# Turning the gated activations of an FFN's first chunk on TensorE instead of VectorE

**Profile.** How to read it: one execution, slowest core, us unless ns; L and a number is a source line. 1 busy time by engine, 2 the same in 40 slices (tenths; PEclk the granted TensorE clock), 3 DMA queues, 4 the chain that set the end, 5 groups by cost and what they waited for, 6 DMA issues and landing times.

```text
span 1395.1 us, 20729 instructions
## 1 busy us (share of the span) xinstructions
PE 1363.3 (98%) x6385; PEld 1127.6 (81%) x6385; DVE 1051.4 (75%) x1871; ACT 751.8 (54%) x1293; POOL 121.9 (9%) x184
## 2 busy tenths in 40 slices
PE   8999999999999999999999899999999999999999
PEld 6788878878788877888888787888788898888887
DVE  6888876777888878888767878888767876676664
ACT  6444465666444455444466754444555565565553
POOL 3322200011111000000011100000013000000000
PEclk9999999999999999999999999999999999999999
DMA  8777747314666647656565435666575513555551
GB/s 269 232 216 217 221 134 254 121 46 136 215 199 198 204 134 225 192 185 195 195 197 185 131 123 196 196 196 203 187 226 167 178 65 107 195 183 185 184 185 46
DMA packets 192314, 248.45 MB, mean 178 GB/s; under 512 B 17130, under 2 KB 130038, under 8 KB 192131
## 3 DMA queue, kind: packets, MB, share of 16 engines
q1 hardware_dynamic: 188704, 242.35, 54.2%
q0 software_dynamic: 3440, 5.36, 1.6%
q10 hardware_dynamic: 115, 0.05, 0.0%
HBM read 244.40 MB, written 1.18 MB: 176 GB/s over the span
## 4 chain that ended last, share of the span: by engine, by line
PE 89%; DVE 6%; ACT 2%; issue 2%; DMA 0%; SPq 0%; ACTq 0%; DVEq 0%
PE ps L289 24%; PE ps L291 24%; PE ps L290 24%; PE ps L326 2%; DVE wlo L282 2%; PE ps L316 2%; PE ps L319 2%; DVE qkv L781 1%; PE ps L981 1%; PE ps L416 1%; PE ps L418 1%; PE ps L417 1%; PE ps L341 1%; ACT whi L274 1%; PE ps L1017 1%
## 5 line engine op out<-in xcount | busy, mean ns | idle before, releaser
L282 DVE TENSOR_TENSOR wlo<-raw,whi 128x1024 fp32r<-128x1024 f32 x450 | 543.1, 1224 | 199.8 <-ACT whi L274 197.7
L274 ACT CAST whi<-raw 128x1024 fp32r<-128x1024 f32 x450 | 464.9, 1050 | 309.1 <-PE ps L291 294.3
L289 PE MATMUL ps<-whi,xhi 128*128 128x512 f32 x1188 | 466.4, 393 | 0.3 <-DVE xlo L520 0.3
L291 PE MATMUL ps<-whi,xlo 128*128 128x512 f32 x1188 | 462.6, 389 | 0.0
L290 PE MATMUL ps<-wlo,xhi 128*128 128x512 f32 x1188 | 462.4, 389 | 0.0
L291 PEld LDWEIGHTS ps<-whi,xlo 128*128 128x128 f32 x1188 | 223.0, 188 | 46.6
L289 PEld LDWEIGHTS ps<-whi,xhi 128*128 128x128 f32 x1188 | 223.4, 188 | 45.9 <-issue 0.5
L290 PEld LDWEIGHTS ps<-wlo,xhi 128*128 128x128 f32 x1188 | 223.2, 188 | 45.8
L781 DVE STREAM_TRANSPOSE qkv<-qkv 32x128 f32<-32x128 f32 x640 | 193.6, 303 | 8.8
L289 PE MATMUL ps<-whi,thi 128*128 128x512 f32 x384 | 152.1, 396 | 12.9 <-DVE qkv L765 8.9
L291 PE MATMUL ps<-whi,tlo 128*128 128x512 f32 x384 | 151.0, 393 | 0.0
(11 more groups left out here) (224 smaller groups left out, 1252.3 us busy)
## 6 DMA issues: line engine op xcount, KB each, us to landing
raw<-in_ffn_wg_dram SPq DMA_DIRECT2D x176, 256.0 KB, 3.3
raw<-in_ffn_wu_dram SPq DMA_DIRECT2D x176, 256.0 KB, 4.1
raw<-in_ffn_wd_dram SPq DMA_DIRECT2D x176, 256.0 KB, 2.9
raw<-in_w_ffn_up_dram SPq DMA_DIRECT2D x88, 256.0 KB, 3.6
raw<-in_w_in_dram SPq DMA_DIRECT2D x80, 256.0 KB, 3.4
raw<-in_diff_w_in_dram SPq DMA_DIRECT2D x48, 256.0 KB, 3.3
raw<-in_na_w_in_dram SPq DMA_DIRECT2D x48, 256.0 KB, 3.3
raw<-in_w_ffn_down_dram SPq DMA_DIRECT2D x44, 256.0 KB, 3.1
```

Of the source, the lines that this page charges most:

```text
L274: nc.scalar.copy(whi[:, s], raw[:, s]).then_inc(s_hi, 1)
L282: nc.vector.tensor_tensor(wlo[:, s], raw[:, s], whi[:, s].bitcast(F32), ALU.subtract).then_inc(s_lo, 1)
L289: nc.tensor.matmul(outs[t], ahi[:, c], whi[:, s, i], start=start, stop=False)
L291: last = nc.tensor.matmul(outs[t], alo[:, c], whi[:, s, i], start=False, stop=stop)
```

**Starting point.**

| | before |
|---|---|
| time, median of 3 (lowest to highest) | 1396.43 us (1396.15 to 1397.14) |
| the profiled execution: its time, its span | 1396.88 us, 1395.1 us |
| TensorE matmul (PE) busy | 1363.3 us, 98% |
| VectorE (DVE) busy | 1051.4 us, 75% |
| ScalarE (ACT) busy | 751.8 us, 54% |
| GpSimd (POOL) busy | 121.9 us, 9% |
| mean granted clock of TensorE | 0.998 of full speed |
| VectorE's block transposes (L781), 640 of them | 193.6 us, 303 ns each |
| VectorE's weight remainders (L282), 450 of them | 543.1 us, 1224 ns each |
| ScalarE's weight roundings (L274), 450 of them | 464.9 us, 1050 ns each |

**Computes.**

```python
def _swiglu(x, wg, wu, wd):
    return (jax.nn.silu(x @ wg) * (x @ wu)) @ wd

def first_block(...):
    h = x
    for i in range(DEPTH):                       # DEPTH = 2
        g = norm_g[i]
        h = h + FFN_RES * _rmsnorm(_swiglu(_rmsnorm(h, g[0]), ffn1_wg[i], ffn1_wu[i], ffn1_wd[i]), g[1])
        ...                                      # attention
        h = h + FFN_RES * _rmsnorm(_swiglu(_rmsnorm(h, g[4]), ffn2_wg[i], ffn2_wu[i], ffn2_wd[i]), g[5])
    return h
```

**Change tried.** In the four plain FFNs, chunk 0 is now turned by TensorE into the PSUM banks Z+2 and Z+3, as chunk 10 was already. ScalarE rounds the turned tile and VectorE forms its remainder from PSUM instead of SBUF. VectorE no longer runs the sixteen block transposes of chunk 0, and forms the remainders of the last four weight units of the stretch one after the other, ahead of the turned tile's. Chunks 1 to 9 and the FFN with the convolution stay as they were.

```diff
+        def by_tensor(c):
+
+            return isinstance(c, int) and c in (0, NCH - 1)
...
             def hidden_t(c):
                 pe.wait_ge(s_hc, 2 * b + 2 * c + 2)
-                if not isinstance(c, int) or c < NCH - 1:
+                if not by_tensor(c):
                     return
                 for j in range(2):
                     for t in range(NT):
...
                 rows_used(act, n0, c, j)
-                nc.scalar.copy(thi[:, j], hT[:, j]).then_inc(s_hth, 1)
+                nc.scalar.copy(thi[:, j], ps[:, Z + 2 + j, 0:S] if by_tensor(c) else hT[:, j]).then_inc(s_hth, 1)
...
-                nc.vector.tensor_tensor(tlo[:, j], hT[:, j], thi[:, j].bitcast(F32),
-                                        ALU.subtract).then_inc(s_htl, 1)
+                nc.vector.tensor_tensor(tlo[:, j], ps[:, Z + 2 + j, 0:S] if by_tensor(c) else hT[:, j],
+                                        thi[:, j].bitcast(F32), ALU.subtract).then_inc(s_htl, 1)
...
             lo(dve, n0 + RING)
             gated(0, Y)
-            lo(dve, n0 + RING + 1)
-            dve.wait_ge(s_hc, 2 * b + 2)
-            turn_blocks(0, range(4))
+            for j in range(1, UP):
+                lo(dve, n0 + RING + j)
             hidden(0, 0)
             hidden(0, 1)
-            lo(dve, n0 + RING + 2)
-            lo(dve, n0 + RING + 3)
```

**Outcome.** The kernel now needs 1.2% less time.

| | before | after |
|---|---|---|
| time, median (lowest to highest) | 1396.79 us (1396.15 to 1399.09) | 1381.01 us (1380.59 to 1381.16) |
| span of the profiled execution | 1395.1 us | 1378.8 us |
| PE busy | 1363.3 us | 1360.5 us |
| DVE busy | 1051.4 us | 1033.5 us |
| mean granted clock of TensorE | 0.998 | 1.000 |

The ratio is 0.9884 with a 95% interval of 0.9866 to 0.9901. The change is worth 15.8 us where 7.1 us were forecast. (Each side has four runs here: the three of before in the table ahead, and one more.)

The account below looks back on a forecast made before the run. The prediction took TensorE, busy for 98% of the span, as the bound. From 1396.4 us it took off 8.9 us of waits and added 1.8 us of transposes: 1389.3 us, between 1387.0 and 1394.0 us.

Parts of the forecast that it names:

- the reason that TensorE waits for the gated product of chunk 1: Plain FFNs: VectorE is behind after 5.04 us of chunk 0's block transposes and five weight remainders; the whole 8.9 us wait goes.
- released by the swish: Third plain FFN, chunk 1: the gated product starts as soon as the swish lets it, about 537 us instead of 539.62 us.
- through with the remainders near 535 us: Two weight remainders move into VectorE's freed 5.04 us, so it finishes the other three near 535 us.
- TensorE's four transposes: Added to TensorE's path in each plain FFN: 0.45 us with a slower restart, 1.8 us in all.
- in each of the four plain FFNs it waits once: TensorE stops once per plain FFN, for a later chunk's gated activations: 8.9 us in all, at most 2.2 us each.
- only its idle time and added work count: TensorE, busy for 98% of the span, bounds the kernel, so only its idle time (8.9 us) and added work (1.8 us) count.

**Why the prediction found the cause and missed three terms of the sum.**

The main cause of the 15.8 us: sixteen block transposes of the first chunk stood in VectorE's queue, which works in order, and TensorE, which bounds the kernel, waited behind them in each of the four plain FFNs, in three of them at two places and not at one. A pair of kernels shows it for 10.95 us. With TensorE turning the first chunk and VectorE otherwise in its old order the time was 1382.50 us; with the same sixteen transposes, 5.04 us for each FFN, added to VectorE's queue as unused work it was 1393.45 us. The new order of VectorE's weight remainders without TensorE's turning gave 1397.34 us against 1397.19: nothing. The 3.74 us from 1397.19 to 1393.45 us came with TensorE's turning while VectorE's queue was as long as before; the turned tile's earlier arrival and a clock that was less often halved have a part in them, and no run separates the two.

These steps were right:
- VectorE's queue was named as the reason that TensorE waits for the gated product of chunk 1. That wait, 8.9 us in four stops, is gone; in the third FFN VectorE now idles 0.88 us ahead of that product and is released by the swish, as was forecast.
- VectorE was to be through with the remainders near 535 us in the third FFN. It is through at 526.4 us in the new trace, where that FFN begins 9.4 us earlier; that is 535.8 us on the old scale.
- TensorE's four transposes were put at 0.45 us for each FFN and lie on its path. They measure 0.35 us up to the next matmul and about 0.1 us in its slower restart.

Two steps failed. The first is "in each of the four plain FFNs it waits once", which made the wait of 8.9 us the only credit of a sum that came to 7.1 us. The second is that for TensorE "only its idle time and added work count", which put the restart after a stop and the clock at nothing. Three terms were missing, and all three stand in the trace of the kernel before.
- In three of the four FFNs TensorE also stopped at the first down unit, 4.0 us in all, for a weight remainder behind the same transposes. The reason why only three: in these ScalarE loads the swish's table ahead of chunk 0 (1283 ns), which delays the swish, the gated product, the transposes and all behind them. With one small activation added that has the table loaded ahead of need, the stops of 1.01 us in the second and fourth FFN were gone, and the one in the first stayed at 2.05 us, where ScalarE had no earlier time to spare. The Trainium skill, page "ScalarE: Activation LUTs", section "What ACT_TABLE_LOAD costs", gives about 1283 ns for the load, and the trace agrees with 1283 ns; the further drain of about 1380 ns that the section adds isn't seen here: the swish starts 0.01 us after the load, and the load moved ahead starts 0.02 us after the rounding before it.
- A stop costs more than its listed idle time. By the spacing of the matmuls the stop of 2.23 us in the third FFN lost 2.50 us and one of 1.01 us lost 1.25 us: about 0.25 us more for each of the seven stops, 1.8 us.
- After the two stops of the first FFN and again of the fourth, TensorE's clock was granted at half (1.2 GHz) and about eight matmuls stood 0.43 us apart instead of 0.23 us: 3.2 us in that execution. The changed kernel's four executions all have a clock of 1.000; before, all but one have 0.997 or 0.998, that one 0.996, among the 25 that ran beside the experiments. The Trainium skill, page "TensorE: Matmul & The Clock Gate", section "What's actually happening", says that the clock is passed whole or in part by how busy the engine has been of late; the traces agree in so far as each halved stretch read here follows a stop.

With 8.9 + 4.0 + 1.8 + 3.2 + 0.3 (TensorE's wait for the first input was 0.4 us instead of 0.7) - 1.8 (TensorE's transposes) the sum is 16.4 us, and the spans of the two profiled executions differ by 16.3 us.

Left open: what decides whether a stop is followed by the halved clock. In the third FFN a single stop of 2.23 us was not followed by it in the kernel before, and one of 2.13 us was with the table loaded ahead.

**What to carry to other kernels.**

Where an engine's queue works in order, ask of work taken out of it what all stood behind it: read every wait of the bounding engine in that stretch, not only the longest line of the list. A stop of TensorE costs more than the idle time listed, first its restart and then perhaps its clock, so the lengths of the matmuls behind a stop belong to the reading. And a change that removes one of several stops can measure as nothing while the clock still falls after the others: with the table loaded early two stops were gone, and the time was 1398.34 us against 1397.19.

**What the runs showed of the hardware that was not expected.**

Single stops of 2.04 to 2.27 us in an otherwise busy stream of matmuls were followed by the halved clock, not each time. With the sixteen transposes put back as unused work the executions fell into two groups, 1392.5 to 1393.6 us at a mean clock of 0.999 to 1.000 and 1397.0 to 1397.4 us at 0.996. Where the halved stretch lay between two stops it cost nothing: with VectorE's new order alone TensorE's two restarts stand 4.78 us apart in the second FFN, with a mean clock of 0.58 over 4 us between them, and 4.78 us apart in the third, where the clock stayed whole. Four 128x128 float32 transposes cost TensorE 0.35 us up to the next matmul, while sixteen 32x128 block transposes of the same tile cost VectorE 5.04 us.
